# Hybrid RG-LRU and attention trunk on eight cores: some blocks turned by a transposing DMA, finer score waits, a longer first down round, loads spread out

## The diff under test

In a unit that carries an LRU mixer, the first two rounds of the first half of the down projection become one round of 8. In an attention unit, scores wait for the one query chunk that they read and no longer for four, and the last two query projections stand two slots earlier. SyncE loads the x blocks of a coming tile one after each third gate/up pair, and the row of gains after pair 12; the squares and norms that use the x blocks are spaced three pairs apart. Where the unit ahead carries no mixer (15 of the 32 units follow such a one), the four blocks of the next feed-forward are no longer turned by TensorE and copied by ScalarE: SyncE issues four transposing DMAs from XT to XNF once the last gate/up pair is done, and the next unit's first matmul waits for the fourth.

```diff
+LONG_ROUNDS = (((0, 8), (8, 12), (12, 16), (16, 22)), ROUNDS[1])
...
+        self.rounds = LONG_ROUNDS if mix == "lru" else ROUNDS
...
-            if i in (10, 12, 14, 16):
-                out.append(("init_square", (i - 10) // 2))
-            if i in (11, 13, 15, 17):
-                out.append(("init_norm", (i - 11) // 2))
+            if i in (8, 11, 14, 17):
+                out.append(("init_square", (i - 8) // 3))
+            if i in (9, 12, 15, 18):
+                out.append(("init_norm", (i - 9) // 3))
...
-        if s in (3, 5):
-            now.append(("store_queries", 2 + (s - 3) // 2))
+        if s in (1, 3):
+            now.append(("store_queries", 2 + s // 2))
...
-        if s in (2, 4):
-            now.append(("queries", 2 + (s - 2) // 2))
+        if s in (0, 2):
+            now.append(("queries", 2 + s // 2))
...
+    if U.mix is None and nxt:
+
+        return (d[0][0] + d[0][1] + d[0][2] + d[0][3] + d[0][4] + first + d[1][0] + d[1][1] + d[1][2] + d[1][3] + end)
...
+        late = d[0][3:]
     else:
-        head = d[0][0] + d[0][1] + d[0][2]
+        head = d[0][0] + d[0][1]
+        late = d[0][2:]
...
+    def by_dma(self, batch):
+
+        kind, u = batch
+        return kind == "f" and u > 0 and self.units[u - 1].mix is None
...
-        if i == 0:
+        if i == 0 and m.by_dma(("f", u)):
+            e.wait_ge(m.tr_ld.sem, m.tr_ld.at((("f", u), NB - 1)))
+        elif i == 0:
             e.wait_ge(m.s_xn.sem, m.s_xn.at((("f", u), NB - 1)))
...
-        if i % 8 == 0:
-            e.wait_ge(m.s_ma.sem, m.s_ma.at(("q", u, 4 * gp + 3)))
+        if i % 8 < 2:
+            e.wait_ge(m.s_ma.sem, m.s_ma.at(("q", u, 2 * g + 1)))
...
     for u, U in enumerate(m.units):
+
+        if U.init is not None:
+            for b in range(NB):
+                e.wait_ge(m.s_gu.sem, m.s_gu.at((u, 3 + 3 * b, 1)))
+                load_x(U.init, b)
+        e.wait_ge(m.s_gu.sem, m.s_gu.at((u, 12, 1)))
         if u:
             e.wait_ge(m.s_xr.sem, m.s_xr.at(("F", u - 1, NB - 1)))
         e.dma_start(out=m.GRF[:, :], in_=m.rows[U.fi]).then_inc(m.grf_ld.sem, m.grf_ld.tick(u, 16))
...
-        if U.init is not None:
-            for b in range(NB):
-                load_x(U.init, b)
         while g < len(m.batches) and m.made_in(m.batches[g - 2]) <= u - 1:
             load_norm_row(g)
             g += 1
+        if u + 1 < len(m.units) and m.by_dma(("f", u + 1)):
+            batch = ("f", u + 1)
+            e.wait_ge(m.s_gu.sem, m.s_gu.at((u, NFF - 1, 1)))
+            for b in range(NB):
+                e.wait_ge(m.s_xt.sem, m.s_xt.at((batch, b)))
+                e.dma_start_transpose(out=m.XNF[:, :, b * 128:(b + 1) * 128], in_=m.XT[:, m.xt(batch, b), :]).then_inc(
+                    m.tr_ld.sem, m.tr_ld.tick((batch, b), 16))
```

More of the change, by code:

```diff
@@ L158, in plan_attn @@
             now += [("mask", s), ("exps", s)]
-        if SOFT < i <= NFF and s not in (3, 5):
+        if SOFT < i <= NFF and s not in (1, 3):
             now.append(("hidden", i - 1))
@@ L180, in plan_down @@
     turn = [[("turn", ("f", u + 1), b)] if nxt else [] for b in range(NB)]
-    d = [[[("down", h2, r)] for r in range(len(ROUNDS[h2]))] for h2 in range(2)]
+    d = [[[("down", h2, r)] for r in range(len(U.rounds[h2]))] for h2 in range(2)]
     row = [[[("row", h2, b)] for b in range(NB)] for h2 in range(2)]
@@ L196, in plan_down @@
         head = d[0][0] + slots[0] + slots[1] + d[0][1] + slots[2] + slots[3] + d[0][2]
+        late = d[0][3:]
     else:
-        head = d[0][0] + d[0][1] + d[0][2]
+        head = d[0][0] + d[0][1]
+        late = d[0][2:]
     return (head + [("out_proj", 0)] + a + [("out_proj", 1)] + z[0] + z[1] + sc[0] + z[2] + ad[0] + sc[1] + sq[0] + z[3]
-            + d[0][3] + ad[1] + sc[2] + sq[1] + nr[0] + ad[2] + d[0][4] + sc[3] + sq[2] + nr[1] + ad[3] + sq[3]
+            + late[0] + ad[1] + sc[2] + sq[1] + nr[0] + ad[2] + late[1] + sc[3] + sq[2] + nr[1] + ad[3] + sq[3]
             + d[1][0] + first + nr[2] + d[1][1] + nr[3] + turn[0] + turn[1] + d[1][2] + turn[2] + turn[3] + d[1][3]
@@ L225, in pieces_of @@
     if name == "down":
-        lo, hi = ROUNDS[step[1]][step[2]]
+        lo, hi = U.rounds[step[1]][step[2]]
         first = step[1] * NFF
@@ L338, in __init__ @@
         self.gi_ld = [count(f"gi{i}") for i in range(2)]
+        self.tr_ld = count("tr")
         self.grf_ld, self.grm_ld, self.gb_ld = count("grf"), count("grm"), count("gb")
@@ L389, in made_in, with turned @@
         return u - 2 if kind == "f" and self.units[u].fi == 2 else u - 1
+    def by_dma(self, batch):
+        kind, u = batch
+        return kind == "f" and u > 0 and self.units[u - 1].mix is None
+    def turned(self, batch, b):
+        if self.by_dma(batch):
+            return self.tr_ld, (batch, b)
+        return self.s_tn, (batch, b)
     def xslot(self, tile, b):
@@ L437, in release @@
             h2, f = divmod(min(4 * n + 3, 2 * NFF - 1), NFF)
-            r = next(r for r, (lo, hi) in enumerate(ROUNDS[h2]) if lo <= f < hi)
+            r = next(r for r, (lo, hi) in enumerate(self.units[u].rounds[h2]) if lo <= f < hi)
             return self.s_dn, (u, h2, r, NB - 1)
@@ L509, in down @@
         U = m.units[u]
-        lo, hi = ROUNDS[h2][r]
+        lo, hi = U.rounds[h2][r]
         slots = {}
@@ L704, in square_down @@
     def square_down(u, h2, b):
-        e.wait_ge(m.s_dn.sem, m.s_dn.at((u, h2, len(ROUNDS[h2]) - 1, b)))
+        e.wait_ge(m.s_dn.sem, m.s_dn.at((u, h2, len(m.units[u].rounds[h2]) - 1, b)))
         col = h2 * 4 + b
@@ L897, in normed @@
         if n >= NXT:
-            e.wait_ge(m.s_tn.sem, m.s_tn.at((m.batches[(n - NXT) // NB], (n - NXT) % NB)))
+            left, key = m.turned(m.batches[(n - NXT) // NB], (n - NXT) % NB)
+            e.wait_ge(left.sem, left.at(key))
         e.wait_ge(m.s_ri.sem, m.s_ri.at((batch, b)))
```

## What the kernel has to compute

```python
def swiglu(x, w_gate, w_up, w_down):
    return (jax.nn.silu(x @ w_gate) * (x @ w_up)) @ w_down
...
for layer in range(DEPTH):                       # DEPTH 2, D_MODEL 1024, D_FF 2816
    f = swiglu(rms_norm(h, norm_ffn[layer, 0, 0]), ...)
    h = h + 0.5 * rms_norm(f, norm_ffn[layer, 0, 1])
    hn = rms_norm(h, norm_mix[layer, 0])
    m = rglru_mixer(hn, ...) if layer % 2 == 0 else swa_sink_attention(hn, ...)
    h = h + rms_norm(m, norm_mix[layer, 1])
    f = swiglu(rms_norm(h, norm_ffn[layer, 1, 0]), ...)
    h = h + 0.5 * rms_norm(f, norm_ffn[layer, 1, 1])
```

## Baseline

| | us |
|---|---|
| time, median of 3 | 4695.67 |
| the profiled execution: its own time | 4697.24 |
| its span (slowest core, core 5) | 4696.2 |
| spans of the eight cores | 4668.1 to 4696.2 |
| TensorE matmul (PE) busy | 4547.9 (97%) |
| VectorE (DVE) busy | 2090.8 (45%) |
| ScalarE (ACT) busy | 2132.8 (45%) |
| GpSimd (POOL) busy | 1396.2 (30%) |

### Profiler output for the unedited kernel

One profiled execution on the slowest core, in us unless ns is written; L12 is line 12 of the kernel. 1 busy time (PEld: TensorE's weight loads), 2 busy tenths in 40 slices (PEclk: granted clock), 3 DMA queues, 4 the chain that ended last, 5 costly groups with the idle time before them and its releaser, 6 DMA issues.

```text
span 4696.2 us, 71260 instructions; the slowest of 8 cores (4668.1 to 4696.2 us)
## 1 busy us (share of the span) xinstructions
PE 4547.9 (97%) x22848; PEld 2082.1 (44%) x22848; DVE 2090.8 (45%) x3510; ACT 2132.8 (45%) x4012; POOL 1396.2 (30%) x2384
## 2 busy tenths in 40 slices
PE   7999999999999999999999999999999999999999
PEld 3444444444444444444444444444444444444444
DVE  2455324553236532456324662255622556226462
ACT  2556226573245622657225562275622646227461
POOL 1231223442123132344212322244412232224341
PEclk9999999999999999999999999999999999999999
DMA  9989898689998999877999899977699989997878
GB/s 190 155 141 166 153 159 155 124 146 175 188 168 156 167 159 162 150 140 126 192 189 167 161 152 173 160 144 147 127 192 189 165 159 156 169 157 143 154 124 164
DMA packets 206856, 747.22 MB, mean 159 GB/s; under 512 B 22944, under 2 KB 23200, under 8 KB 206496
## 3 DMA queue, kind: packets, MB, share of 16 engines
q0 software_dynamic: 180864, 650.20, 82.1%
q1 hardware_dynamic: 25632, 92.47, 6.2%
HBM read 1375.91 MB, written 16.78 MB: 297 GB/s over the span
## 4 chain that ended last, share of the span: by engine, by line
PE 71%; DMA 11%; ACT 10%; issue 4%; DVE 2%; POOL 1%; ACTq 0%; DVEq 0%; SPq 0%; POOLq 0%
PE psall L528 23%; PE psall L499 17%; PE psall L504 17%; DMA W<-wgu 7%; PE psall L550 6%; PE psall L544 4%; ACT L789 3%; ACT WS L789 2%; ACT L682 2%; DMA W<-wmix 2%; DMA W<-wdn 2%; PE psall L488 1%; PE psall L577 1%; ACT SG L682 1%; POOL NS L1070 1%
## 5 line engine op out<-in xcount | busy, mean ns | idle before, releaser
L499 PE MATMUL psall<-XNF,W 128*128 128x512 bf16 x5632 | 1334.2, 380 | 38.0 <-DMA W<-wgu 35.1
L504 PE MATMUL psall<-XNF,W 128*128 128x512 bf16 x5632 | 1331.5, 379 | 0.3
L528 PE MATMUL psall<-W,H 128*128 128x512 bf16 x5632 | 1241.4, 380 | 29.8 <-DMA W<-wdn 16.0
L852 DVE TENSOR_TENSOR H<-SG,psall 128x512 bf16<-128x512 bf16 x704 | 483.4, 688 | 1256.8 <-PE psall L504 1029.5
L682 ACT ACTIVATE SG<-psall 128x512 bf16<-128x512 f32 x704 | 418.5, 597 | 1088.3 <-PE psall L499 1086.0
L528 PEld LDWEIGHTS psall<-W,H 128*128 128x128 bf16 x5632 | 547.7, 98 | 686.2 <-issue 45.1
L499 PEld LDWEIGHTS psall<-XNF,W 128*128 128x128 bf16 x5632 | 537.7, 98 | 701.3 <-issue 90.7
L504 PEld LDWEIGHTS psall<-XNF,W 128*128 128x128 bf16 x5632 | 550.9, 98 | 668.1 <-issue 6.6
L1067 POOL DMA_DIRECT2D W<-wgu x704 | 388.7, 555 | 846.3 <-PE psall L504 625.3
L859 DVE TENSOR_TENSOR WS<-psall,GRF 128x512 f32<-128x512 f32 x256 | 172.7, 690 | 709.4 <-ACT JK L707 709.4
L707 ACT ACTIVATE JK<-psall 128x512 bf16<-128x512 f32 x256 | 151.7, 595 | 591.5 <-PE psall L528 591.5
(11 more groups left out here) (89 smaller groups left out, 3393.6 us busy)
## 6 DMA issues: line engine op xcount, KB each, us to landing
W<-wgu POOLq DMA_DIRECT2D x704, 512.0 KB, 16.6
W<-wdn POOLq DMA_DIRECT2D x352, 512.0 KB, 12.5
W<-wmix POOLq DMA_DIRECT2D x168, 512.0 KB, 15.6
GI<-rows SPq DMA_DIRECT2D x48, 512.0 KB, 20.8
X<-x SPq DMA_DIRECT2D x32, 512.0 KB, 23.3
GRF<-rows SPq DMA_DIRECT2D x32, 512.0 KB, 8.6
out<-X SPq DMA_DIRECT2D x32, 512.0 KB, 7.3
GRM<-rows SPq DMA_DIRECT2D x16, 512.0 KB, 12.8
```

The costliest lines, as they stand in the source:

```text
L499: ins = e.matmul(m.PS[base], lhsT=m.W[:, s, kc * 128:(kc + 1) * 128], rhs=m.XNF[:, kc, :], start=kc == 0, stop=kc == NCH - 1)
L504: ins = e.matmul(m.PS[base + 1], lhsT=m.W[:, s, 1024 + kc * 128:1152 + kc * 128], rhs=m.XNF[:, kc, :], start=kc == 0, stop=kc == NCH - 1)
L528: ins = e.matmul(m.PS[m.down_bank(u, h2, b)], lhsT=m.H[:, f, b * 128:(b + 1) * 128], rhs=m.W[:, slots[v // 4], v % 4 * 512:v % 4 * 512 + 512],
L852: e.tensor_tensor(out=m.H[:, i, :], in0=m.SG[:, i % 2, :], in1=m.PS[base + 1], op=ALU.mult).then_inc(m.s_hh.sem, m.s_hh.tick((u, i)))
```

## Timing with the edit

The kernel now needs 4.2% more time.

| | before | after |
|---|---|---|
| runs compared, us | 4693.76, 4695.67, 4695.97, 4698.03 | 4882.22, 4890.79, 4907.14 |
| ratio to before, 95% interval | | 1.0421 (1.0387 to 1.0455) |
| the profiled execution: its own time | 4697.24 | 4882.22 |
| its span | 4696.2 | 4881.2 |
| TensorE busy / not busy in the span | 4547.9 / 148.3 | 4545.6 / 335.6 |

The kernel is 4.2% slower, where 4654 us had been forecast.

What follows compares the result with a forecast made beforehand. TensorE was taken to bound the kernel, provided the DMA engines still deliver the weights. Savings of 57 us less a 15 us charge net 42 us: 4695.67 to about 4654 us, in 8 of 10 cases 4615 to 4725 us.

Steps and rivals of the forecast that it cites:

- The DMA's own time: Four transposing DMAs of 256 KB per plain unit move 1 MB at 150 to 160 GB/s, about 7 us of the engines' time.
- The down phase lasts 39 us, so the blocks should be there: In plain units, the blocks turned by DMA should land within the 39 us down phase, before the next unit's first matmul.
- A ring of 8 slots hides most of the delay: The 8 slots were to hide most of the delay from the added transposing DMAs, leaving 1 us a unit, 15 us.
- The charge of 1 us a unit: Delay charged for the transposing DMAs beside the weights in each plain unit: 1 us a unit, 15 us in all.
- The turns: Fifteen plain units lose TensorE's turns of 128x128 chunks, 2.1 us a unit: 32 us saved, all on the path.
- The longer first round: In the down projection, hidden rows of the last pairs get time to arrive: 11 us saved of 13.8 us in 8 waits.
- The finer score wait: Takes most of the 7.4 us that scores wait for stored queries: 6 us saved.
- The spread loads: Loads no longer meet the weight stream in a burst: 8 us saved of 35.1 us of waits for gate/up weights.
- The strongest way to the other side: Transposing DMA several times slower than plain; fourth block or weights late, 10 us lost in 15 units: about 4790 us.

## Afterwards

### Why the prediction was wrong: the transposing DMAs cost the weight stream its engines

The main cause: 60 transposing DMAs of 256 KB each were put beside a weight stream that already kept the 16 DMA engines 0.93 busy in a plain unit. With TensorE turning those blocks again and all else of the change kept, the kernel took 4678.8 us, against 4882.2 us with the DMAs, 203 us less. With plain copies of the same rows in place of the transposing DMAs it took 4733.0 us, in one run: some 149 of the 203 us come with the transposing, and 54 us with the mere transfer of these blocks at this place.

- **The DMA's own time was mis-sized.** The prediction let 1 MB a unit move at the 150 to 160 GB/s of the weights, about 7 us of all engines. The traces give 4.4 us a block, 17.8 us a unit. Plain copies of the same 256 KB in the same pieces took 1.3 us a block in the same place, 5.3 us a unit, so the estimate fits a copy and the transposing makes it dear. With 16 of the 2048 columns left of the weights that load in that phase, which still left the engines 0.64 busy there, a transposing DMA took 2.0 us: more than half of its time appears only beside the full weight stream. The Trainium skill, Advanced Engine Details and Errata, section X-Bar Transpose (TRN2), has transposing DMAs as fast as regular ones; this measurement, 4.4 us against 1.3 us, differs, and it decides.
- **"The down phase lasts 39 us, so the blocks should be there": this step failed.** In the unit traced the four blocks took 57 us from the first issue to the last landing, 18 us more than the phase, and TensorE waited for the fourth in 11 to 15 of the 15 places, 132.9 to 193.0 us in all on each of the eight cores.
- **"A ring of 8 slots hides most of the delay": this step failed outright.** A ring lets a load be some slots late; it makes no capacity. A plain unit had 0.93 x 117 = 109 us of DMA work in 117 us. 17.8 us more make 127 us, 10 us too many, in 15 units some 150 us. That is an estimate, as packets of two queues overlap; the waits confirm its order. Where the DMAs ran beside TensorE's own turns, with no matmul waiting for them, TensorE waited 187 us for weights instead of 50 us on the slowest core (98 to 187 us instead of 30 to 52 us on the eight cores), and the kernel still took 4871 to 4912 us, some 39 us of it by a wait that this experiment itself brought in. So the 193 us that the next unit's first matmul waits for the fourth block is mostly how the overload shows in the change, and not a mere deadline: during that wait the ring refills (after one of 19 us the DMA engines stood still for 5 us), and the waits for gate/up weights even fall, from 35.1 us to 8.4 us. Overload isn't all of it: plain copies make only 109 + 5.3 = 114 us of work in 117 us, and yet TensorE waited 27 to 58 us for them on the four cores read. The charge of 1 us a unit was in truth some 13 us of waiting for the fourth block (193.0 / 15), and by the whole loss, with the 32 us of turns that the DMAs had saved, some 16 us (235 / 15). The Trainium skill, DMA: Bandwidth & Descriptors, section Issuing engines are not separate DMA queues, says that DMAs from SyncE and GpSimd run on the same 16 engines and interleave; the traces agree: in the 57 us of those four blocks the weights' packets took 75.4% and the transposing DMAs' 35.6% of the time of the same 16 engines.
- **A cost that wasn't seen: the clock.** TensorE lost its full clock in the long waits. Less the turns (31.7 us), 4547.9 us of busy time should be 4516.2 us, and with the weights thinned out and no such wait it was 4515.3 us. The change had 4545.6 us, so 29 us went to matmuls at a lower clock: in a wait of 19 us the granted clock fell to 0.50 (1.2 GHz), and after it the first eight took 3.57 us instead of 1.89 us. On the slowest core the books close: 187 us more idle time, 29 us slower matmuls, 32 us of turns saved, 185 us in all.
- **The turns: right.** 32 us were forecast; TensorE's turns went from 105.7 us to 74.0 us.
- **The longer first round: wrong, 11 us forecast, none found.** The down projection waited 8 times for the hidden rows, 13.8 us before and 13.5 us with this part of the change and TensorE's turns. The wait stands ahead of the first matmul of the first round (block 0 waits for the hidden rows of the last pair but one), and a longer round comes after it. The order of the waits in `down` shows that: `s_hh` at pair 20 is asked for before any matmul of block 0. In the trace too the wait stands ahead of the round: 1.7 us ahead of the 48 matmuls that start the down phase at 452 us.
- **The finer score wait: right**, 6 us were forecast and the 7.4 us went. **The spread loads: mostly moved, not won.** 8 us were forecast. With TensorE's turns, waits for gate/up weights fell by 11.8 us and those for down weights rose by 10.7 us on the slowest core; over the eight cores the mean of all waits for weights fell by 6 us. No run has the spread loads alone, so whether they did it is not shown.
- **The strongest way to the other side was named**, a transposing DMA several times slower than a plain one with 10 us lost a unit and 4790 us, and a slowdown of over 2% was given a chance of 0.13. It was too cheap by about 90 us: the real charge was some 16 us a unit, not 10, with the slower clock in it, and the gains were 49 us (17 us by which the change with TensorE's turns beat the kernel before, and the 32 us of turns), not 57 us.

Open: why a transposing packet lasts longer beside the weights. A block took 1.9 to 2.2 us beside the thinned weights, 3.1 to 4.3 us with two blocks a unit, 3.8 to 5.3 us with four, and 3.7 to 7.1 us where no matmul waited for them, each over the eight cores; the last three overlap, so only the first step is clear. The traces show packet times, not what a packet waits for. Open too is what holds the plain copies up. Whether transposing DMAs held to one at a time would pay less was not tried.

### What to carry to other kernels

Before work goes from an engine to a DMA, add its engine time to the share of the stage that it lands in, not to the span's mean: at 0.93 of 117 us there were 8 us to spare, and the change wanted 18 us. Transfers that fit can still come late, as the plain copies did. A ring of buffers hides lateness, never a lack of throughput; an experiment that runs the new transfers with nobody waiting for them tells the two apart. And a saving of 2 us of matrix work a unit can't pay for a wait that also costs the clock.

### What the runs showed of the hardware

- A transposing DMA of 128 x 1024 bf16 from SBUF to SBUF took 1.9 to 2.2 us of all 16 engines with a thinned weight stream and 3.1 to 7.1 us beside a full one, by run and core; a plain copy in pieces of 256 bytes took 1.1 to 1.3 us beside the full one.
- Beside it packets of weights can last longer: in one stretch of 8 us in a down phase they took 1.5 us each, against 0.34 us over the whole span before, and the engines moved 52 GB/s. Over the whole span it doesn't show: the weights' packets took 3885 us of the engines, against 3856 us before.
- The issuing itself isn't free: a transposing DMA kept SyncE's queue for 1.2 us at the least, 8.4 us in the median and 27.2 us at most beside the weights.
- After 19 us of idle time TensorE began at half its clock; its first 16 matmuls took 6.05 us from the start of one to the start of the next group (640.02 to 646.07 us), the 16 after them 3.45 us (646.07 to 649.52 us).
